# A two-layer diffusion step on 8 cores: order of work around the second half of attention, and the order of weight loads

### Which function is being tuned?

```python
def swiglu(h, w_gate, w_up, w_down):
    return (jax.nn.silu(h @ w_gate) * (h @ w_up)) @ w_down

# trunk, for l = 0 and 1 (mod = SiLU(cond) @ w_ada[l] + b_ada[l], nine vectors of 1,024)
hh = modulate(rms_norm(x, g[0]), mod[:, 0], mod[:, 1])
x = x + 0.5 * mod[:, 2] * swiglu(hh, ...)
hh = modulate(rms_norm(x, g[1]), mod[:, 3], mod[:, 4])
x = x + mod[:, 5] * Mixer_l(hh)
hh = modulate(rms_norm(x, g[2]), mod[:, 6], mod[:, 7])
x = x + 0.5 * mod[:, 8] * swiglu(hh, ...)

# Mixer_0
q, k, v, xb, gb = split(hh @ w_in)              # 512 columns each, 8 heads of 64
q, k = rms_norm per head                        # k, v and the final states are outputs too
o = neighbourhood or context attention(q, k, v)
y_b = rglru_bidir(xb, gb, ...)                  # convolution, gates, scans in both directions, gelu
y = concatenate([o, y_b]) @ w_out
# Mixer_1: real part of a 2-D DFT, then @ w_out_c
```

### What was edited?

It touches three places. (1) The square of unit 5 moves from GpSimd to VectorE, straight behind its copy; `qk_rs(5)` goes ahead of `exp_a(4)` and `exp_a(5)` on ScalarE; `exp_a(6)` and `exp_a(7)` go behind the second exponential of the second attention call; `qk(5)` goes ahead of the four `a_a` on VectorE. (2) The first block of the output projection (t = 0, d = 0) is issued before the last `weighted`. The first eight blocks of layer 0 write PSUM tiles 0 to 3 instead of 4 and 5, and the wait for all 16 calls of attention becomes one for 14 calls ahead of t = 0 and for 16 ahead of t = 1. (3) In feed-forward 1, 2 and 3 the down weights are loaded behind gate/up slabs 1 to 9, one at a time and at the end two, instead of two behind each of slabs 3 to 8. In feed-forward 1 the six modulation slabs come at pairs 10, 15, 20, 25, 30, 35 instead of 6, 10, 16, 22, 28, 34.

```diff
--- before.py
+++ after.py
@@ -40,7 +40,7 @@
 
 ADA_PRO = [(0, 2), (0, 3), (0, 0), (0, 1)]
 ADA_GU = {0: {14: (0, 4), 20: (0, 5)},
-          1: {6: (0, 16), 10: (0, 17), 16: (1, 2), 22: (1, 3), 28: (1, 0), 34: (1, 1)},
+          1: {10: (0, 16), 15: (0, 17), 20: (1, 2), 25: (1, 3), 30: (1, 0), 35: (1, 1)},
           2: {8: (1, 8), 16: (1, 9), 24: (1, 6), 32: (1, 7), 36: (1, 10)},
           3: {8: (1, 16), 16: (1, 17)}}
 ADA_DN = {0: {0: (0, 8), 2: (0, 9), 4: (0, 6), 6: (0, 7)},
@@ -87,6 +87,8 @@
 GELU_N = (2, 4, 5, 6)
 
 CONV0, CONV1 = (0, 7, 14), (7, 14, 25)
+
+OUT_PS = [o % 4 if o < 8 else 4 + o % 2 for o in range(32)]
 
 V_PS = (4, 5, 4, 5, 0, 1, 0, 1)
 
@@ -460,22 +462,34 @@
                         if d == 0 and t == 1:
                             ss_added(nb)
 
+        def out_block(l, t, d):
+
+            o = l * 16 + t * 8 + d
+            filled(("out", l, d // 4))
+            if l == 1 and d == 0:
+                q.wait_ge(s_fcd, 8 + 8 * (t + 1))
+                q.wait_ge(s_fmid, 4 * (t + 1))
+                q.wait_ge(s_xup, 48)
+            if l == 0 and d == 0:
+                q.wait_ge(s_aob, 14 + 2 * t)
+                q.wait_ge(s_yb, 4)
+            if l == 0 and t == 0:
+                if d >= 4:
+                    q.wait_ge(s_ox, d - 3)
+            else:
+                q.wait_ge(s_ox, o - 1)
+            w = slab(("out", l, d // 4))
+            for k in range(8):
+                ins = e.matmul(PS[OUT_PS[o]], w[:, k, (d % 4) * 128:(d % 4) * 128 + 128], mixed_rows(l, k, t),
+                               start=k == 0, stop=k == 7)
+            ins.then_inc(s_om, 1)
+
         def out_proj(l):
             nb = NORM[l, 2]
             for t in range(2):
                 for d in range(8):
-                    o = l * 16 + t * 8 + d
-                    filled(("out", l, d // 4))
-                    if l == 1 and d == 0:
-                        q.wait_ge(s_fcd, 8 + 8 * (t + 1))
-                        q.wait_ge(s_fmid, 4 * (t + 1))
-                        q.wait_ge(s_xup, 48)
-                    q.wait_ge(s_ox, o - 1)
-                    w = slab(("out", l, d // 4))
-                    for k in range(8):
-                        ins = e.matmul(PS[4 + o % 2], w[:, k, (d % 4) * 128:(d % 4) * 128 + 128], mixed_rows(l, k, t),
-                                       start=k == 0, stop=k == 7)
-                    ins.then_inc(s_om, 1)
+                    if l == 1 or t == 1 or d > 0:
+                        out_block(l, t, d)
                     if d > 1:
                         ss(nb + t, d - 2)
                     elif t == 1:
@@ -628,6 +642,8 @@
             for n in range(n0, n1):
                 if n + 2 < n1:
                     scores(n + 2)
+                if n == NI - 1:
+                    out_block(0, 0, 0)
                 weighted(n)
                 for what in FILL.get(n, ()):
                     if what[0] == "q":
@@ -707,8 +723,6 @@
             ada(*ADA_MIX[2])
             qk_ss(5)
             attention(J_END[1], J_END[3])
-            q.wait_ge(s_aob, 16)
-            q.wait_ge(s_yb, 4)
             out_proj(0)
 
         def channel(n):
@@ -935,6 +949,9 @@
                     quotient(ITEMS[n - 2][0])
                 if n in NORMS_AT:
                     qk_rs(NORMS_AT[n])
+                if n == J_END[1] + 1:
+                    exp_a(6)
+                    exp_a(7)
                 if n in ROOTS_AT:
                     for jd in range(ROOTS_AT[n], ROOTS_AT[n] + 4):
                         root(jd)
@@ -966,11 +983,9 @@
                 gelu2(j)
             for m in range(8, 16):
                 sigmoid(m)
+            qk_rs(5)
             exp_a(4)
             exp_a(5)
-            qk_rs(5)
-            exp_a(6)
-            exp_a(7)
             attention(J_END[1], J_END[3])
             q.wait_ge(s_yb, 4)
             out_proj(0)
@@ -1176,7 +1191,7 @@
             for t in range(2):
                 for d in range(8):
                     q.wait_ge(s_om, l * 16 + t * 8 + d + 1)
-                    stt(X[:, t, d, :], PS[4 + d % 2], gate_of(l, 1, d), X[:, t, d, :], ALU.mult, ALU.add).then_inc(s_ox, 1)
+                    stt(X[:, t, d, :], PS[OUT_PS[l * 16 + t * 8 + d]], gate_of(l, 1, d), X[:, t, d, :], ALU.mult, ALU.add).then_inc(s_ox, 1)
                     if l == 0 and t == 1 and d == 2:
                         for i in range(2):
                             q.wait_ge(s_nk[i], 64)
@@ -1393,13 +1408,14 @@
             i_xc(4)
             i_xc(5)
             qk_f32(5)
+            qk_sq(5)
             i_xc(6)
             ada(*ADA_MIX[1])
             i_xc(7)
             ada(*ADA_MIX[2])
+            qk(5)
             for jd in range(4, 8):
                 a_a(jd)
-            qk(5)
 
             qk_f32(6)
             u_s(4)
@@ -1505,8 +1521,8 @@
                         load_down(fi, i)
                     if use[2] == 7:
                         e.dma_start(out=BD[:], in_=bd_d).then_inc(s_bd, 16)
-                if fi > 0 and use[0] == "f" and 3 <= use[2] < 9:
-                    for i in range(2 * (use[2] - 3), min(NG, 2 * (use[2] - 3) + 2)):
+                if fi > 0 and use[0] == "f" and 1 <= use[2] < 10:
+                    for i in ((0,), (1,), (2,), (3,), (4,), (5,), (6,), (7, 8), (9, 10))[use[2] - 1]:
                         load_down(fi, i)
 
         for use in ada_uses(ADA_PRO):
@@ -1572,7 +1588,6 @@
         conv(2)
         load(("bt", 2))
         load(("a", 0, 14))
-        qk_sq(5)
         load(("bt", 3))
         load(("a", 0, 15))
         qk_sq(6)
```

### What does the profiler show before the change?

How to read it: one execution, slowest core, us unless ns; L and a number is a source line. 1 busy time by engine, 2 the same in 40 slices (tenths; PEclk the granted TensorE clock), 3 DMA queues, 4 the chain that set the end, 5 groups by cost and what they waited for, 6 DMA issues and landing times.

```text
span 1320.0 us, 17499 instructions; the slowest of 8 cores (1313.2 to 1320.0 us)
## 1 busy us (share of the span) xinstructions
PE 1212.8 (92%) x6414; PEld 562.2 (43%) x6414; DVE 558.2 (42%) x839; ACT 422.9 (32%) x602; POOL 120.5 (9%) x171
## 2 busy tenths in 40 slices
PE   1599999999795879998999999999998999999999
PEld 1244444444352344443444444444444444444444
DVE  1133412345887554454435443445544253432111
ACT  3351111237777673511111341111133254111100
POOL 1001000012262000011000001100000000110000
PEclk9999999999898788999999999999998999999999
DMA  9969966314426185499983108999415414994011
GB/s 181 199 108 160 173 115 115 74 17 100 108 41 107 38 135 97 81 156 173 172 156 65 32 1 133 171 172 160 83 32 153 71 32 79 165 172 80 17 56 56
DMA packets 27938, 139.75 MB, mean 106 GB/s; under 512 B 5072, under 2 KB 5328, under 8 KB 15952
## 3 DMA queue, kind: packets, MB, share of 16 engines
q0 software_dynamic: 22096, 121.12, 54.7%
q1 hardware_dynamic: 5760, 17.52, 3.9%
HBM read 251.33 MB, written 8.40 MB: 197 GB/s over the span
## 4 chain that ended last, share of the span: by engine, by line
PE 78%; DMA 11%; ACT 5%; DVE 3%; issue 3%; POOL 0%; DVEq 0%; ACTq 0%; POOLq 0%
PE pp L378 40%; PE pp L452 23%; DMA RING<-wgu 7%; DMA RING<-wada 4%; PE pp L476 4%; PE pp L731 2%; PE pp L619 2%; ACT SCR L794 1%; PE pp L602 1%; PE pp L605 1%; PE pp L493 1%; PE pp L539 1%; ACT HID L794 1%; ACT WD L794 1%; PE pp L518 1%
## 5 line engine op out<-in xcount | busy, mean ns | idle before, releaser
L378 PE MATMUL pp<-H,RING 128*128 128x512 bf16 x2880 | 632.1, 381 | 22.0 <-DMA RING<-wgu 14.4
L378 PEld LDWEIGHTS pp<-H,RING 128*128 128x128 bf16 x2880 | 280.8, 98 | 364.1 <-issue 34.6
L794 ACT ACTIVATE SCR<-pp 128x512 f32<-128x512 f32 (+2 forms) x230 | 154.8, 674 | 520.8 <-PE pp L378 470.2
L452 PE MATMUL pp<-HID,WD 128*128 128x512 bf16 x1408 | 306.3, 379 | 0.0
L1030 DVE TENSOR_TENSOR HID<-SCR,pp 128x512 bf16<-128x512 f32 x176 | 121.0, 688 | 352.6 <-PE pp L378 345.9
L452 PEld LDWEIGHTS pp<-HID,WD 128*128 128x128 bf16 x1408 | 137.1, 98 | 164.2
L1033 DVE SCALAR_TENSOR_TENSOR X<-pp,COEF,X 128x512 f32<-128x512 f32 x96 | 72.1, 751 | 222.2 <-PE pp L452 191.8
L794 ACT ACTIVATE SCR<-X 128x512 bf16<-128x512 f32 (+1 forms) x96 | 59.0, 627 | 226.4 <-DVE X L1033 193.6
L1033 DVE SCALAR_TENSOR_TENSOR SCR<-RING,SCF,SCR 128x512 f32<-128x512 bf16 x133 | 99.6, 749 | 8.3
L794 ACT ACTIVATE H<-SCR,MOD,COEF 128x512 bf16<-128x512 f32 x96 | 71.9, 808 | 20.4 <-DVE MOD L1030 14.1
L1030 DVE TENSOR_TENSOR SCR<-X,SCR 128x512 f32<-128x512 f32 x96 | 62.4, 687 | 20.3 <-ACT SCR L794 19.0
(11 more groups left out here) (108 smaller groups left out, 657.1 us busy)
## 6 DMA issues: line engine op xcount, KB each, us to landing
RING<-wgu POOLq DMA_DIRECT2D x44, 1024.0 KB, 19.6
RING<-wada POOLq DMA_DIRECT2D x36, 1024.0 KB, 13.2
WD<-wdn POOLq DMA_DIRECT2D x44, 512.0 KB, 22.7
RING<-win POOLq DMA_DIRECT2D x5, 1024.0 KB, 8.8
X<-xin SPq DMA_DIRECT2D x2, 2048.0 KB, 16.2
RING<-wout POOLq DMA_DIRECT2D x4, 1024.0 KB, 10.8
yout<-X SPq DMA_DIRECT2D x16, 256.0 KB, 2.0
RING<-btab POOLq DMA_DIRECT2D x4, 896.0 KB, 8.5
```

Of the source, the lines that this page charges most:

```text
L378: ins = e.matmul(out, wv[:, k, cols], H[:, k, tk(t)], start=k == 0, stop=k == 7)
L452: ins = e.matmul(PS[4 + g % 2], WD[:, f, d * 128:(d + 1) * 128], HID[:, f, tk(t)], start=f == 0, stop=f == NF - 1)
L794: return e.activation(out=out, in_=in_, func=func, **kw)
```

### How long did it take before?

| What | Value |
|---|---|
| Time, median of 3 runs | 1323.44 us (1322.81 to 1324.34) |
| Profiled execution, its own time | 1321.78 us |
| Its span, slowest of 8 cores | 1320.0 us (cores 1313.2 to 1320.0) |
| TensorE (PE) busy | 1212.8 us, 92% |
| VectorE (DVE) busy | 558.2 us, 42% |
| ScalarE (ACT) busy | 422.9 us, 32% |
| GpSimd (POOL) busy | 120.5 us, 9% |
| DMA | 139.75 MB, mean 106 GB/s |
| Chain that ended last | PE 78%, DMA 11%, ACT 5%, DVE 3%, issue 3% |

### What was expected?

TensorE was taken to bound the kernel; 2.5 us (second attention call) + 6.5 us (output projection) + 7 us (feed-forward 1) = 16 us less, 1307.5 us, between 1300 and 1315 us.

### Did it help?

The edit saved 0.83% of the run time.

| | Before | After |
|---|---|---|
| Time, median | 1323.49 us | 1312.18 us |
| Ratio, 95% interval | | 0.9917 (0.9905 to 0.9928) |
| Profiled execution, its span | 1320.0 us (cores 1313.2 to 1320.0) | 1310.1 us (cores 1302.9 to 1310.1) |

The change saves 11.0 us by the ratio (0.0083 x 1323.49). One of the six runs after, 1519.16 us with the cores of one die at a granted clock near 0.82, is not in the ratio. The forecast was 16 us less, 1307.5 us. The page of the kernel after: span, PE's busy time, PE's busy tenths and granted clock in 40 slices, the chain's shares, and the costliest group with its idle time.

The account below looks back on a forecast made before the run.

Parts of the forecast that it names:

- The third term of the sum: Feed-forward 1, where TensorE waits for slabs: 7 us recovered of the 9.4 us idle in the 100 us from 600.
- the first: Start of the second attention call: scores 4.6 us sooner, two moved exponentials taking 2.2 us of ScalarE there, 2.5 us kept.
- The output projection, forecast 6.5 us: End of attention: first block fills 1.71 us idle, next ones need 14 divided calls; block 2 ends near 498, not 504.6.
- the bytes stay the same but leave earlier and evenly: Feed-forward 1's loads: the same bytes sent earlier and evenly, so 7 us of TensorE's 9.4 us idle is recovered.
- The way to the other side: Feed-forward 2 and 1: late slabs give back 9 us and some 3 more, 1326 us; slower by over 0.2%: chance 0.03.

### Why was the prediction right in direction and range, and which term was wrong?

The kernel went from 1323.5 to 1312.2 us (ratio 0.9917), where 1307.5 us was forecast within 1300 to 1315. TensorE is the bound, and the time came from the three places where it idled, as forecast. The third term of the sum was mis-sized by 4 us, the first by about 1 us.

**Main cause of the outcome.** The largest part of the 11 us is the output projection: its first block fills the wait before the last weighted values, and the next ones no longer wait for the last quotient. From the last weighted values to the projection's end the time fell from 35.6 to 29.3 us on the mean of the cores, and with this part alone the kernel took 1316.45 us (ratio 0.9948). The largest part of what was missed is the new order of the modulation slabs: with the change whole but those slabs at their old pairs the kernel took 1303.48 us (ratio 0.9858).

**The second attention call, forecast 2.5 us.** The call was to start 4.6 us sooner and keep 2.5 us once the moved exponentials were paid. It starts 2.4 us sooner on the mean of the cores and keeps 1.6 us. Alone, this part measured 2.5 us (1.3 to 3.8): there the call starts 3.2 us sooner and 2.0 us are kept. Both steps were mis-sized, and the errors in part cancel: the start was taken too early, and behind it the call lost 0.8 to 1.1 us, where 2.2 us were counted for the moved exponentials. The prediction took ScalarE's table load as done before the norm, but with no exponential ahead of the norm the load (1.28 us) stands behind the wait for the sums and ahead of the logarithm: 421.19, then 422.48, where before it stood at 417.10 ahead of two exponentials. And with the square on VectorE, the bias add of the modulation slab comes later, so that the next slab's product waits 2.55 us instead of 1.15 us, and the sums of squares behind it start at 420.46 instead of 418.70 (1.2 us of this later start stood on this core before the place that was changed: the modulation product ahead starts at 415.71 instead of 414.47). The Trainium skill, "ScalarE: Activation LUTs", section "What ACT_TABLE_LOAD costs", gives the load as about 1283 ns, and the trace agrees (1.28 us). The same section adds a drain of about 1380 ns, about 2.66 us for a switch; the trace differs: an exponential ends at 435.22, the load starts at 435.24 and the square root at 436.53, so the switch took 1.31 us.

**The output projection, forecast 6.5 us.** It brought 6.2 us. Here idle time and clock came out as read: six matmuls that took 2.72 us behind the gap took 1.46 us. The wait for 14 instead of 16 divided calls has its share: the second and third blocks start at 492.97 and 494.69, and the last division ends only at 495.53. What it is worth apart from the first block's move was not tried.

**Feed-forward 1, forecast 7 us of the 9.4 us idle.** It brought 3.0 us (the gate and up products took 161.7 us instead of 164.7), and 3.0 us alone. The step that failed was "the bytes stay the same but leave earlier and evenly". It holds for the down weights: spread, and with the modulation slabs at their old pairs, these products fell from 164.0 us (in the kernel with the output projection's part alone) to 154.3 us, the same on all eight cores, without a wait for a slab. The down loads begin earlier there, and from gate/up slab 6 on fewer of them stand ahead (seven instead of ten ahead of slab 8, counted from 0). It does not hold for the modulation slabs: evenly spaced by pair number, they go out later and leave gaps in the transfers (DMA share 0.83 and 0.91 in the windows from 560 to 600 us, against 1.03 and 0.98 with the old pairs). From 560 to 620 us the transfers moved 1.4 MB less than with the old pairs on the slowest core, 1.2 MB less on the mean; at 172 GB/s that is 7.9 and 7.0 us, and TensorE waited from 620 us on. So 7.4 of the 9.7 us that the spread down weights would bring were given back. With only the first two modulation slabs back the products took 159.0 us; putting the other four back brought the larger part. Shown is that the new pairs cost the time, and that fewer bytes from 560 to 620 us go with waits behind, both in the whole change and with two slabs back; which slot's late release makes each gap was not tried by itself.

The bytes moved by 620 us price the order of the modulation slabs only. With the down weights back in pairs and the modulation slabs at the new pairs, the transfers moved 1.3 MB more from 560 to 620 us than in the whole change, and the products still took 164.6 us, 2.9 us more: a gate/up slab issued at the same time (608.08 and 608.09) landed 19.0 us after its issue instead of 13.7 us, with two more down loads issued ahead of it. That these loads ahead are the whole cost of the pairs was not tried.

The loss is there only together with the spread. With the down weights in pairs, the new places of the modulation slabs cost 0.6 us, which is within the 0.7 us by which the products' time differs between the three kernels that leave their loads alone. So the gain of one order and the loss of the other could not be added up one by one.

**The way to the other side.** Slabs of feed-forward 2 were to come late, since the down weights' wait now stands ahead of the third gate/up slab. From the down product of feed-forward 1 to the end, 623.8 us became 623.9 us. It did not happen, and counting nothing for feed-forward 2 and 3 was right. Nor did the earlier arrival at feed-forward 1 run into its transfers: with the output projection's part alone its gate and up products took 164.0 us, against 164.7 us before, as the slots are given up by TensorE's own progress and the loads came earlier with it.

**On the rate.** From 620 to 660 us, with the DMA share at 1.01 to 1.04, the old kernel, the changed one and those with all six or two modulation slabs back show 170 to 173 GB/s, whatever the order of the loads; so bytes not moved early are not caught up later. The weights are float32 in memory and bfloat16 on the chip, so twice the bytes are read (251.33 MB read by the page, for 139.75 MB moved by the queues). The Trainium skill, "DMA: Bandwidth & Descriptors", section "Specifications", puts a core's share of the memory at about 358 GB/s; twice 172 is 344 GB/s, an estimate that lies 4% below it. No run here tells that limit from another one.

### What carries over to other kernels?

When transfers fill a stretch, look at what comes ahead of it: count the bytes that each order has moved by then, and divide the shortfall by the full rate. Then look at which bytes they are: a load that is needed late, issued ahead of one that is needed now, can delay it at the full rate too. Here the first count priced the order of the modulation slabs (7.0 us for 7.4, 4.2 us for 4.7) and missed that of the down weights. "Evenly spread" has to hold for bytes over time as the buffers come free, and a load that is issued behind a buffer's release is not spread by giving it a rounder number in the program. Where a change bundles two orders of the same transfers, try each of them in the presence of the other; here one gave 9.7 us and the other took back 7.4 us.

When work is moved ahead of another function on ScalarE, ask which instruction the table load now hangs on.

### What did the runs show of the hardware?

A wait of TensorE can cost more than its length. In the kernel after, timeline of PE: start, length, matmul count, [idle before].

```profile
637.21 13.97 PE L380 MATMUL pp<-H,RING 128*128 128x512 bf16 x64 [1.00 <-DMA RING<-wgu]
655.79 4.43 PE L380 MATMUL pp<-H,RING 128*128 128x512 bf16 x10 [4.60 <-DMA RING<-wgu]
```

The 64 matmuls behind the short wait took 0.22 us each; behind 4.60 us idle the first ten took 0.44 us each, and the granted clock of the window from 640 us was 0.84. So the full rate (2.4 GHz) had fallen to the lower level of 1.2 GHz behind this wait. The waits for slabs (6.1 us) and these ten matmuls at half the rate (about 2.2 us more) make 8.3 of the 8.8 us by which feed-forward 1's gate and up products took longer on this core than in the kernel with the modulation slabs at their old pairs.
